# Hybrid decoder layer on 8 cores: a new load order and column-blocked w_ada for the first tile, and a new order of work in the last tile

**Trace summary.** How to read it: one execution, slowest core, us unless ns; L and a number is a source line. 1 busy time by engine, 2 the same in 40 slices (tenths; PEclk the granted TensorE clock), 3 DMA queues, 4 the chain that set the end, 5 groups by cost and what they waited for, 6 DMA issues and landing times.

```text
span 590.7 us, 12719 instructions; the slowest of 8 cores (586.5 to 590.7 us)
## 1 busy us (share of the span) xinstructions
PE 514.8 (87%) x4121; PEld 268.4 (45%) x4121; DVE 372.1 (63%) x548; ACT 297.2 (50%) x396; POOL 347.9 (59%) x363
## 2 busy tenths in 40 slices
PE   0047987798999999999999999999999999999970
PEld 0043564245544465446544654465446454564430
DVE  2669424858379745865576558665766573548867
ACT  2343143662836347644666556744774386154350
POOL 8000015555866856785478547864787369555796
PEclk9999989698999989999999999999999999999995
DMA  8999999479931478338823692249325812582123
GB/s 158 193 167 158 191 226 198 81 101 232 214 85 51 114 183 206 74 92 179 233 47 109 185 234 39 108 141 231 95 80 147 209 22 86 123 274 37 43 101 142
DMA packets 68033, 82.51 MB, mean 140 GB/s; under 512 B 29921, under 2 KB 52065, under 8 KB 67842
## 3 DMA queue, kind: packets, MB, share of 16 engines
q1 hardware_dynamic: 58082, 66.03, 43.0%
q0 software_dynamic: 9888, 15.66, 17.7%
HBM read 64.57 MB, written 16.78 MB: 138 GB/s over the span
## 4 chain that ended last, share of the span: by engine, by line
PE 62%; DMA 11%; POOL 8%; DVE 7%; issue 5%; SPq 3%; ACT 2%; DVEq 1%; ACTq 0%; POOLq 0%
PE pF L410 33%; PE pF L479 15%; PE pF L432 5%; DMA xin<-x 4%; PE pF L455 4%; DMA wout<-w_out 3%; SPq L312 2%; DMA ubuf<-wtab 2%; POOL wout L1216 2%; PE pF L481 2%; DMA arena<-arena 2%; DVE arena L887 2%; POOL scr L1121 1%; DVE arena L893 1%; POOL scr L1125 1%
## 5 line engine op out<-in xcount | busy, mean ns | idle before, releaser
L410 PE MATMUL pF<-hT,win 128*128 128x512 bf16 x1280 | 287.4, 383 | 12.6 <-ACT hT L609 7.0
L410 PEld LDWEIGHTS pF<-hT,win 128*128 128x128 bf16 x1280 | 125.2, 98 | 165.0 <-issue 20.3
L479 PE MATMUL pF<-wout,arena 128*128 128x512 bf16 x448 | 105.8, 379 | 0.0
L1121 POOL TENSOR_TENSOR scr<-ubuf 128x527 f32<-128x527 f32 x32 | 34.1, 1064 | 84.0 <-DVE arena L862 76.8
L1148 POOL TENSOR_TENSOR fball<-fball,gpbt 128x1024 f32<-128x1024 f32 x28 | 66.0, 2356 | 4.2 <-ACT fball L660 4.0
L1150 POOL TENSOR_TENSOR fball<-fball,gpbt 128x1024 f32<-128x1024 f32 x28 | 65.9, 2354 | 4.0
L479 PEld LDWEIGHTS pF<-wout,arena 128*128 128x128 bf16 x448 | 43.5, 98 | 51.7
L822 DVE SCALAR_TENSOR_TENSOR vsrc<-pF,colt,arena 128x512 bf16<-128x512 f32 x32 | 36.0, 1139 | 35.1 <-PE pF L410 25.4
L660 ACT ACTIVATE fball<-fball,fstat 128x1024 f32<-128x1024 f32 x28 | 34.4, 1238 | 40.6 <-POOL fstat L1110 40.6
L589 ACT ACTIVATE xn<-xin,lstat 128x1024 bf16<-128x1024 f32 x32 | 39.4, 1242 | 30.7 <-POOL lstat L1100 30.5
L862 DVE SCALAR_TENSOR_TENSOR arena<-scr,ubuf 128x512 bf16<-128x512 f32 x32 | 22.0, 689 | 49.7 <-POOL scr L1129 31.5
(11 more groups left out here) (125 smaller groups left out, 682.4 us busy)
## 6 DMA issues: line engine op xcount, KB each, us to landing
xin<-x SPq DMA_DIRECT2D x35, 512.0 KB, 10.2
fball<-x SPq DMA_DIRECT2D x28, 512.0 KB, 7.3
y<-fball SPq DMA_DIRECT2D x28, 512.0 KB, 2.6
win<-w_in POOLq DMA_DIRECT2D x5, 1024.0 KB, 51.9
v<-vsrc SPq DMA_DIRECT2D x64, 68.0 KB, 2.6
arena<-arena SPq DMA_DIRECT2D x64, 64.0 KB, 2.4
wout<-w_ada POOLq DMA_DIRECT2D x4, 512.0 KB, 16.8
arena<-w_ada POOLq DMA_DIRECT2D x4, 512.0 KB, 29.7
```

What stands on the lines that cost most here:

```text
L410: ins = e.matmul(bk[:], lhsT=win[:, kc, m * 128:(m + 1) * 128], rhs=hT[k % 2][:, kc, :], start=(kc == 0), stop=(kc == 7))
L479: e.matmul(bk[:], lhsT=lhs, rhs=wout[:, kc, h * 512:(h + 1) * 512], start=(kc == 0), stop=False)
L1121: ins = e.tensor_tensor(out=a[:, 1:W], in0=src[:, 1:W], in1=src[:, 0:W - 1], op=ALU.add)
```

**Old kernel.**

| what | value |
|---|---|
| time, median of 3 runs | 593.34 us (593.07 to 595.67) |
| the profiled execution: its own time, its span on the slowest core | 592.28 us, 590.7 us |
| busy: PE, DVE, POOL, ACT | 87%, 63%, 59%, 50% |
| PE busy in tenths, 40 slices of 14.8 us | `0047987798999999999999999999999999999970` |
| one 128x512 matmul of the projections | 379 to 383 ns as recorded, 64 of them in 13.8 us |
| one half of `residual` (DVE) and its statistics | 685 ns and 694 ns |
| DMA in the first eight slices of 15 us: share busy | 0.86, 1.02, 1.07, 1.14, 1.11, 1.10, 1.05, 0.33 |

**Reference program.**

```python
def reference(x, c, w_ada, b_ada, w_in, b_in, w_pool, b_pool, ls_pool, w_dw, b_dw,
              ln_conv_g, ln_conv_b, w_pw, b_pw, w_out, b_out, ln_post_g, ln_post_b):
    # x (4, 8192, 1024), c (4, 1024), w_ada (1024, 3072), w_in (1024, 2560), all float32
    mod = silu(c) @ w_ada + b_ada
    shift, scale, gate = split(mod, 3)
    h = layer_norm(x) * (1.0 + scale[:, None, :]) + shift[:, None, :]
    u_a, z_a, glu_b, z_b = split(h @ w_in + b_in)          # 512, 512, 1024, 512 columns

    pooled = causal_multiscale_pool(u_a)                   # windows 2, 4, 8, 16, minus u_a
    y_a = (einsum("bsgc,gcd->bsgd", pooled, w_pool) + b_pool) * ls_pool * silu(z_a)

    v = glu_b[..., :512] * sigmoid(glu_b[..., 512:])
    v = causal_depthwise_conv(v, w_dw, b_dw)               # 31 taps
    v = silu(layer_norm(v) * ln_conv_g + ln_conv_b)
    y_b = (v @ w_pw + b_pw) * silu(z_b)

    y = concatenate([y_a, y_b]) @ w_out + b_out
    return layer_norm(2 ** 0.25 * x + gate[:, None, :] * y) * ln_post_g + ln_post_b
```

**Modification.**

- Loads: `wtab` and the `w_in` columns of `sig` and `a` now stand first in GpSimd's queue, then `w_ada` in 8 pieces of 256 columns by all 1024 rows (before, 8 pieces of 128 rows by 2048 columns), then the rest of `w_in`. A partition's run in such a piece is 256 elements (before, 2048).
- Tile 0: shift and scale come in four steps, each for two of the eight channel blocks; after each step the seven groups `sig` 0 to 3 and `a` 0 to 2 add those two blocks in seven PSUM banks. A fourth of the convolution weights is now built between the steps.
- Tile 0 to 1: `conv_norm(0)` stands behind one `pooled_out` instead of three, two `h_out` stand ahead of `std_c`, and a small Sqrt activation ahead of them; GpSimd's `rs_x(5)` and `rs_x(6)` stand ahead of the last weight loads.
- Last tile: four `out_proj` of tile 6 stand before the statistics matmuls (as in tiles 2 to 6), the statistics before `za`, `std_c` ahead of the `za` activations. The affine of rows NL + 2 goes from GpSimd to VectorE, and both of its tiles are stored in halves.

```diff
@@ -66,10 +66,9 @@
     for k in range(NT):
         b = k - 1
         order += [("sig", k, j) for j in range(4)]
+        order += [("a", k, j) for j in range(4)]
         if k == 0:
             order += [("sigh", 0, j) for j in range(4)]
-        order += [("a", k, j) for j in range(4)]
-        if k == 0:
             order += [("ah", 0, j) for j in range(4)]
         else:
             order += [("pw", b, j) for j in range(4)] + [("gl", b, j) for j in range(4)]
@@ -83,15 +82,16 @@
             order += [("tp", 1, q) for q in range(4)]
             order += [("zb", k, j) for j in range(2, 4)]
         else:
-            mid = 4 if 1 < k < NT - 1 else 0
+            mid = 4 if k > 1 else 0
             order += [("cv", k, j) for j in range(4)] + [("op", b, i) for i in range(mid)]
-            order += [("za", k, j) for j in range(4)]
-            order += [("st", k, 0)]
-            order += [("zb", k, j) for j in range(4)]
             if k < NT - 1:
+                order += [("za", k, j) for j in range(4)] + [("st", k, 0)]
+                order += [("zb", k, j) for j in range(4)]
                 order += [("op", b, i) for i in range(mid, 8)]
             else:
-                order += [("op", b, i) for i in range(6)]
+                order += [("st", k, 0)] + [("za", k, j) for j in range(4)]
+                order += [("zb", k, j) for j in range(4)]
+                order += [("op", b, i) for i in range(4, 6)]
                 order += [("pw", k, j) for j in range(4)] + [("gl", k, j) for j in range(4)]
                 order += [("op", b, i) for i in range(6, 8)]
                 order += [("op", k, i) for i in range(8)]
...
+        return "modcol", 8
...
-        wa = [wof[:, i * 2048:(i + 1) * 2048] for i in range(4)] + [arena[:, i, :] for i in range(4)]
+        arf = arena[:].rearrange("p a b -> p (a b)")
+        wa = [f[:, i * 4096:(i + 1) * 4096].rearrange("p (k s c) -> p k s c", s=2, c=256)
+              for f in (wof, arf) for i in range(2)]
...
@@ -364,17 +367,16 @@
             b = NT - 2
             store(4 * b + 2)
             store(4 * b + 3)
-            for s in range(2):
-                store(NL + s)
-            n = NL + 3
-            for h in range(2):
-                e.wait_ge(S["affd"], h + 1)
-                e.dma_start(out=y[n * 128:(n + 1) * 128, h * 512:(h + 1) * 512],
-                            in_=fb(n)[:, h * 512:(h + 1) * 512]).then_inc(S["d_stl"], 16)
-            store(NL + 2)
+            store(NL)
+            store(NL + 1)
+            for n in (NL + 2, NL + 3):
+                for h in range(2):
+                    e.wait_ge(S["affd"], 2 * (n - NL - 2) + h + 1)
+                    e.dma_start(out=y[n * 128:(n + 1) * 128, h * 512:(h + 1) * 512],
+                                in_=fb(n)[:, h * 512:(h + 1) * 512]).then_inc(S["d_stl"], 16)
...
@@ -502,22 +504,37 @@
                 transposes(0, q)
 
             e.wait_ge(S["siluc"], 2)
-            bk = take("mod", 0, 0)
             e.wait_ge(S["init"], 5)
-            e.matmul(bk[:, 0:16], lhsT=ident[:], rhs=zcol[:], start=True, stop=False)
-            for kc in range(8):
-                e.wait_ge(S["d_wa%d" % kc], 16)
-                for j in range(16):
-                    ins = e.matmul(bk[:, j:j + 1], lhsT=wa[kc][:, j * 128:(j + 1) * 128],
-                                   rhs=siluc16[:, kc:kc + 1], start=False, stop=(kc == 7 and j == 15))
-            ins.then_inc(S["mod"], 1)
-
-            for j in range(4):
-                in_proj("sig", 0, j, 12 + j)
+            mk = take("mod", 0, 0)
+            early = [("sig", j, 12 + j) for j in range(4)] + [("a", j, 8 + j) for j in range(3)]
+            banks = []
+            for p in range(4):
+                e.wait_ge(S["d_wa%d" % (2 * p)], 16)
+                e.wait_ge(S["d_wa%d" % (2 * p + 1)], 16)
+                if p > 0:
+                    e.wait_ge(S["modcol"], 2 * p)
+                e.matmul(mk[:, 0:16], lhsT=ident[:], rhs=zcol[:], start=True, stop=False)
+                for kc in range(8):
+                    for j in (2 * p, 2 * p + 1, 8 + 2 * p, 9 + 2 * p):
+                        ins = e.matmul(mk[:, j:j + 1],
+                                       lhsT=wa[p][:, kc, j // 8, (j % 2) * 128:(j % 2 + 1) * 128],
+                                       rhs=siluc16[:, kc:kc + 1], start=False, stop=(kc == 7 and j == 9 + 2 * p))
+                ins.then_inc(S["mod"], 1)
+                if p == 0:
+                    e.wait_ge(S["d_win3"], 16)
+                    e.wait_ge(S["d_win2"], 16)
+                    for kind, j, m in early:
+                        banks.append(take(kind, 0, j))
+                for kc in (2 * p, 2 * p + 1):
+                    e.wait_ge(S["htm"], kc + 1)
+                    for (kind, j, m), bk in zip(early, banks):
+                        ins = e.matmul(bk[:], lhsT=win[:, kc, m * 128:(m + 1) * 128], rhs=hT[0][:, kc, :],
+                                       start=(kc == 0), stop=(kc == 7))
+                        if kc == 7:
+                            ins.then_inc(S["ip"], 1)
+            in_proj("a", 0, 3, 11)
             for j in range(4):
                 in_proj_halo("sigh", j, 12 + j)
-            for j in range(4):
-                in_proj("a", 0, j, 8 + j)
             for j in range(4):
                 in_proj_halo("ah", j, 8 + j)
             for j in range(4):
@@ -551,19 +568,22 @@
                     in_proj("u", k, j, j)
                 for i in range(4):
                     conv(k, i)
-                mid = 4 if 1 < k < NT - 1 else 0
+                mid = 4 if k > 1 else 0
                 for i in range(mid):
                     out_proj(b, i)
+                if k == NT - 1:
+                    stats(k)
                 for j in range(4):
                     in_proj("za", k, j, 4 + j)
-                stats(k)
+                if k < NT - 1:
+                    stats(k)
                 for j in range(4):
                     in_proj("zb", k, j, 16 + j)
                 if k < NT - 1:
                     for i in range(mid, 8):
                         out_proj(b, i)
                 else:
-                    for i in range(6):
+                    for i in range(4, 6):
                         out_proj(b, i)
                     pointwise(k)
                     for g in range(4):
...
-            for i in range(4):
-                square(0, i)
+            square(0, 0)
+            square(0, 1)
             norm_x(7)
+            square(0, 2)
+            square(0, 3)
             norm_x(8)
             zb_out(0, 0)
             zb_out(0, 1)
+            e.activation(out=sqt[:], in_=epst[:], func=AF.Sqrt).then_inc(S["sqt"], 1)
+            h_out(1, 0)
+            h_out(1, 1)
             std_c(0)
-            for c in range(8):
+            for c in range(2, 8):
                 h_out(1, c)
             zb_out(0, 2)
             zb_out(0, 3)
@@ -751,16 +776,19 @@
                     norm_x(nx + 3)
                 for i in range(4):
                     square(k, i)
+                if not more:
+                    std_c(k)
                 for j in range(4):
                     za_out(k, j)
                     if more:
                         h_out(k + 1, 2 * j)
                         h_out(k + 1, 2 * j + 1)
                 zb_out(k, 0)
-                std_c(k)
+                if more:
+                    std_c(k)
                 for j in range(1, 4):
                     zb_out(k, j)
-                mid = 1 < k < NT - 1
...
@@ -772,10 +800,11 @@
             b = NT - 2
             final(4 * b + 2)
             final(4 * b + 3)
-            for n in range(NL, NL + 3):
+            for n in range(NL, NL + 2):
                 std_f(n)
                 nm_f(n)
                 final(n)
+            std_f(NL + 2)
             std_f(NL + 3)
...
-            e.wait_ge(S["mod"], 1)
-            e.tensor_tensor(out=modcol[:], in0=bank("mod", 0, 0)[:, 0:16], in1=col(C_BADA, 16),
-                            op=ALU.add).then_inc(S["modcol"], 1)
-            e.wait_ge(S["modcol"], 1)
-            e.tensor_scalar(out=modcol[:, 8:16], in0=modcol[:, 8:16], scalar1=1.0, scalar2=None,
-                            op0=ALU.add).then_inc(S["modcol"], 1)
-            e.wait_ge(S["modcol"], 2)
-            e.wait_ge(S["htr"], 8)
-            for c in range(8):
-                e.tensor_scalar(out=hT[0][:, c, :], in0=hT[0][:, c, :], scalar1=modcol[:, 8 + c:9 + c],
-                                scalar2=modcol[:, c:c + 1], op0=ALU.mult, op1=ALU.add).then_inc(S["htm"], 1)
+            for p in range(4):
+                mk = bank("mod", 0, 0)
+                e.wait_ge(S["mod"], p + 1)
+                e.tensor_tensor(out=modcol[:, 2 * p:2 * p + 2], in0=mk[:, 2 * p:2 * p + 2],
+                                in1=col(C_BADA + 2 * p, 2), op=ALU.add).then_inc(S["modcol"], 1)
+                e.scalar_tensor_tensor(out=modcol[:, 8 + 2 * p:10 + 2 * p], in0=mk[:, 8 + 2 * p:10 + 2 * p],
```

(117 more changed lines are left out.)

**Forecast.** The prediction took TensorE as dense from tile 1 to the last output projection, so only head and tail could move the end: 593.3 - 4 (head) - 1.5 (tail) = 588 us, between 580 and 600.

**Effect.** Run time went up by 0.91%.

The changed kernel takes 598.34 us (median; 597.24 to 599.84), against 593.07 us of the kernel before (591.33 to 595.67) beside it: a ratio of 1.0091, 95% interval 1.0062 to 1.0120. It is slower by 5.3 us. Repeated later it was 1.0110 (1.0077 to 1.0143), 597.48 us against 591.23 us.

What follows compares the result with a forecast made beforehand.

Steps and rivals of the forecast that it cites:

- The price of the small packets: Loads of w_ada: a 0.5 KB packet costs about 74 ns, adding 5 to 9 us of real time.
- u starts about where it did: Start of the kernel: about 3 us of 9.1 remain behind w_ada's last piece, but dearer packets eat that gain.
- 3 us less wait before tile 1 and a warmer clock, 4 us in all: Before tile 1: norm no longer waits for window sums, 3 us less; warmer TensorE 1 to 2 us; sum 4 less.
- The norm 6 us later in the last tile: Last tile: four output projections and residuals precede the norm, ending it about 6 us later; pointwise projection at about 554.
- The end 1 to 2 us earlier: Last tile's drain: GpSimd rid of 5 us, VectorE does halves in 0.7 to 1.1 us; end 1 to 2 earlier.
- The way to slower that the prediction named: Loads: small packets cost nearly 117 ns, pushing tile 1 back over 15 us, about 604 us; slower given 0.25.

**Why the prediction was wrong.**

The prediction was 588 us, 5 us faster; the change made the kernel 5.3 us slower (598.34 against 593.07 us). The main cause is two costs of about the same size, each shown by undoing it in the whole change: the loads of w_ada in short runs (with the same pieces contiguous in memory 591.78 us instead of 597.48), and the new order of the last tile, with four output projections and their residuals ahead of the convolution's norm (with that order undone 590.28 us instead of 597.48). Against them stand a gain of about 3 us in the last drain and one of about 4 us in the head, which the price of the short runs uses up. Two steps failed: in the head, that the first `u` projection starts about where it did; in the tail, that the end comes 1 to 2 us earlier. "The head" is the change of load order, column blocks and order of work in tiles 0 and 1.

**The price of the small packets: right.** Said: 74 ns of an engine for a packet of 0.5 KB, and 5 to 9 us of real time. Measured: 2769 packets took 123.2% of 16 engines for 10 us, 71 ns each. The rate was 172 GB/s with 4 KB written for each run and 140 GB/s with 0.5 KB, which is 5.6 us for 4.19 MB; and 5.5 us lie between the new head alone with contiguous pieces (587.31 us) and without (592.85 us). The Trainium skill, page "DMA: Bandwidth & Descriptors", section "Specifications", gives 512 B and up as the size for line rate; here a run of 512 B written (1 KB read, converted on the way) cost a fifth of the rate that 4 KB had, and the measurement decides.

**"u starts about where it did": the step that failed in the head.** Said: only 3 us of matmuls are left behind the last piece of w_ada instead of 9 us, and that gain pays for the packets. Measured with the head alone: the first u leaves PSUM at 73.1 us instead of 67.9, 5 us late. The sum had no term for the new order of the loads. w_ada now stands behind two blocks of w_in, and even with contiguous pieces the last step of shift and scale falls at 54.1 us instead of 43.8, with short runs at 60.2. What follows it shrank from 24 us to 13, more than the 6 us said. So with contiguous pieces u leaves PSUM at 66.9 us: moving matmuls under the loads won back just what the new order of the loads cost, and nothing was left to pay for the packets.

**3 us less wait before tile 1 and a warmer clock, 4 us in all: right in the sum, by luck in its parts.** The forecast stopped at tile 1's first projections. There the gain was far larger than said: the 7.0 us wait disappeared, and tile 1's 64 matmuls took about 14 us instead of 18. With the head alone the way from the first u to the end of tile 0's pointwise projection took 49.9 us instead of 60.8. But from there to the end of the gate matmuls it took 11.3 us instead of 4.6, so that 6.7 of the 10.9 us were lost again, for which the prediction had no term. Behind tile 1's start VectorE was late, since the norm now ran ahead of three pooled_out and GpSimd's window sums waited for those (in the changed kernel 9.1 us idle up to 111.97, and the last pooled_out at 122.1 instead of 112.0). TensorE waited for PSUM banks that VectorE empties, and the gate matmuls then took 5.5 instead of 3.6 us. With VectorE's glu pulled forward the wait moved on to the gate (4.8 us). With the norm put back it returned to the start of tile 1 (5.1 us), the group projections waited no more, and the kernel took 599.06 us, a ratio of 1.0148. What is kept of the gain is the 4 us that the forecast had: the head alone with contiguous pieces, where u is not late, takes 587.31 against 591.54 us. With the short runs it takes 592.85 us, a ratio of 1.0013: no gain.

**The norm 6 us later in the last tile: right.** It ended 5.7 us later against the convolution's end, about the time of the four residuals ahead of it, and TensorE waited 5.6 us. The pointwise projection started 4.9 us later (33.0 instead of 28.1 us behind the convolution). Left out was the clock: after that wait TensorE had a granted clock of 0.50, 1.2 GHz, up to 560 us, and the projection took 5.4 us instead of 3.6. From the convolution's end the last matmul came 7.0 us later in the kernel with the last tile alone. The order was undone only as a whole; that its cost is the norm's, and not that of the statistics or of `std_c`, which moved with it, is read from these rows.

**The end 1 to 2 us earlier: the step that failed in the tail.** With the pointwise projection 6 us late it needed 7 to 8 us from the drain; the drain gave 4.5 (18.9 to 14.4 us behind the last matmul). The halves of the affine on VectorE (512 of 1024 columns in one instruction) were priced at 0.7 to 1.1 us as if GpSimd were idle. But GpSimd's own tiles come from the same late matmuls, so it ran to 590.2 us. The first four halves took 0.9, 2.8, 2.8 and 0.7 us: the two of 2.8 us stand beside GpSimd's two last instructions (2.79 and 2.60 us), and the four behind them took 1.39 us for two and 1.40 us for two. The Trainium skill, page "SBUF — State Buffer", section "SBUF: two separate sides", has VectorE, when its instruction has two inputs in SBUF, and GpSimd share one pair of ports, which one of them holds for a whole instruction; the trace agrees, with 2.8 us for a half that meets a GpSimd instruction of that length and 0.7 without. The prediction also took GpSimd for the one that ended last (586.5 us), but in the rows of the kernel before VectorE's last half ends at 587.1: more halves went to an engine that was just as late. In all the last tile cost 1.7 us (593.25 against 591.54 us, 1.0040) where its drain alone, with the old order, won 3.4 us (588.10 us, 0.9946).

**What stays open.** The head alone (1.0013) and the last tile alone (1.0040) make 1.0053, the whole 1.0091 and 1.0110. Of the 2.2 to 3.4 us between, 0.9 is a gain of the new head at the last pointwise projection which the new order swallows; the rest was not found. With the new head TensorE also stands still for some 4 us in the first two convolutions and their statistics matmuls, against 0.2 us before (median of the cores); what causes this was not tried. The way to slower that the prediction named, packets of 0.5 KB as dear as those of 1 KB, did not come about: 2769 of them moved in 10 us, where 1577 of 1 KB did. The head with contiguous pieces together with the drain alone, without the new order, was not run.

**What to carry to other kernels.**

A gain under the loads counts only if the loads still end when they did: first find when the last byte that the first matmul needs will land in the new order, and only then what is hidden behind it. Follow a removed wait to the next two or three waits of the same engine, and look at what the engine that releases them has to do first; moving one of its items forward makes those behind it late (here 6.7 of 10.9 us won were lost again). In the last tile, work put ahead of a norm on the same engine delayed the norm one to one (5.7 us) and cost the lower clock on top (1.8 us); here the drain was worth taking alone (588.10 us) and the reordering was not.

**What the runs showed of the hardware.**

- Short runs in a converting load (float32 read, bfloat16 written): 172, 160 and 140 GB/s with all DMA engines full, for 4 KB, 1 KB and 0.5 KB written at a time (the middle one is w_in's in the kernel before).
- TensorE stood still in the middle of tile 0's and tile 1's convolution and its statistics matmuls with nothing to wait for, in every kernel with the new head: 4.5 us in all on the median core in the changed kernel, 3.7 to 5.7 in the others, against 0.2 us before. In the kernel before it is seen at the statistics matmuls only, on four of the cores, up to 4.9 us. The timeline of the changed kernel, core 3:

```profile
88.34 3.80 PE L434 MATMUL pF<-v,wconv 128*128 128x64 bf16 x123
96.31 2.15 PE L434 MATMUL pF<-v,wconv 128*128 128x64 bf16 x37 [4.16 <-issue]
```

  A packet of 16384 bytes of the queue of instructions moved in that gap, at 93.85 us. Over all traces, such a packet moved in, or ended at most 0.5 us ahead of, 122 of the 123 stalls of over 1 us. They come about every 10 us in any case, so this is a close coincidence and not a proof. The Trainium skill, page "Runtime: NRT & Kernel Launch", section "Instruction fetch mechanics", says that instructions are fetched in blocks of 16 KiB by DMA, mostly hidden; the packet's size agrees, and here the fetch may not have been hidden. Why it shows so much more with the new head was not tried.
- A wait cost TensorE about 2 us more in the work behind it: after one of 5.6 us, 5.4 instead of 3.6 us for the 16 matmuls of the pointwise projection; after four of 3.8 us in all, 5.5 instead of 3.6 for the gate's 16.
- One half of the affine on VectorE (128x512 float32) took 2.8 us when it met an instruction of GpSimd of 2.6 to 2.8 us, and 0.7 us when it did not.
